# Layer norms fed one token tile at a time, activation tables set inside the stages, first transfers on GpSimd's queue

## What was changed

In every norm VectorE takes token tile 1 first and works on tile 0 between the steps of tile 1; the last two weight tiles ahead of a norm are multiplied for token tile 1 first and then for tile 0. The table of the square root is loaded by an operation on one element inside the stage ahead. ScalarE splits weight tiles between the quarters of a norm. At the start four transfers are issued by GpSimd in place of ScalarE. Mixer AB transposes its first half of the output into other memory ahead of the gate's rows. Mixer C makes GELU (in its tanh form) and the sigmoid of an exponential and VectorE operations. Below is the diff, cut to its core.

```diff
-    def split_to(self, tiles):
-        while self.S.splittable(self.half, tiles):
+    def split_to(self, tiles, stop=None):
+        while self.S.splittable(self.half, tiles) and (stop is None or self.S.halves[self.half][0] < stop):
             self.split_half(self.half)
...
-    def fed(self, n=1):
+    def split_next(self, n):
+        for _ in range(n):
+            if self.S.splittable(self.half, self.tile):
+                self.split_half(self.half)
+                self.half += 1
+    def fed(self, n=1, own=None):
         self.tile += n
-        self.split_to(self.tile)
+        self.split_to(self.tile, own and self.tile + own)
...
 class Pool(Low):
...
+    def load(self, name, dst, src):
+        sig = self.S.load(name)
+        self.eng.dma_start(dst, src).then_inc(sig.sem, sig.step((name,)))
...
+    def last_rows(self, q, k, *stats):
+        S, m0 = self.S, self.half
+        for t in (1, 0):
+            for half in range(2):
+                a = S.accs[2 * t + half]
+                for n in range(2):
+                    m = m0 + 2 * n + half
+                    self.wait_ge(S.hi, "half", m)
+                    h, l = S.split(m)
+                    if stats:
+                        sh, sl = stats[n](t)
+                    else:
+                        self.await_T(k + n, t)
+                        sh, sl = S.h_stat(k + n, t)
+                    self.mm(a, sh, h, False, False)
+                    self.low(m)
+                    self.mm(a, sh, l, False, False)
+                    ins = self.mm(a, sl, h, False, n == 1)
+                    if t == 0:
+                        self.out(ins, ("half", m), *([("rows", q, t, half)] if n else []),
+                                 *([("rows", q)] if n and half else []))
+                    elif n:
+                        self.out(ins, ("rows", q, t, half))
+        self.half += 4
+        self.tile += 2
...
-def take_quarter_act(act, S, t, k0, *name):
+def take_quarter_act(act, S, t, k0, *name, aside=False):
     b = S.bank[(*name, t, k0)]
+    to = S.aside[:, 0] if aside else S.hH[:, k0:k0 + 4]
     act.wait_ge(S.product, *name, t, k0)
-    act.cp(S.hH[:, k0:k0 + 4, 128 * t:128 * t + 128], b.rearrange("p (k t) -> p k t", k=4),
+    act.cp(to[:, :, 128 * t:128 * t + 128], b.rearrange("p (k t) -> p k t", k=4),
            (*name, "hH", t, k0), ("drained", (*name, t, k0)))
...
     def act(self, act):
         S, q = self.S, self.q
-        act.wait_ge(S.vdone, "eps")
-        act.act(S.warm, S.eps, ACT.Sqrt)
-        for t in (1, 0):
-            st = S.st[:, 32 * t:32 * t + 32]
-            act.wait_ge(S.vdone, "mu", q, t)
-            if self.residual:
+        if self.residual:
+            for t in (1, 0):
+                st = S.st[:, 32 * t:32 * t + 32]
+                act.wait_ge(S.vdone, "mu", q, t)
                 act.act(self.square, S.hrow[:, t, :], ACT.Square, bias=st[:, 2:3], accum=st[:, 1:2])
                 act.act(st[:, 3:4], st[:, 1:2], ACT.Sqrt, ("sd", q, t), bias=S.eps, scale=1.0 / 1024.0)
-            else:
+        else:
+            for t in (1, 0):
+                st = S.st[:, 32 * t:32 * t + 32]
+                act.wait_ge(S.vdone, "mu", q, t)
                 act.act(st[:, 3:4], st[:, 1:2], ACT.Sqrt, ("sd", q, t), bias=S.eps)
+        if self.held:
+            act.tile += 2
         if self.turn:
-            for t, c in self.QUARTERS:
+            for i, (t, c) in enumerate(self.QUARTERS):
+                act.split_next((1, 0, 1, 1)[i])
                 b = S.bank["hT", q, t, 4 * c]
...
             self.router(dve)
-        for t in (1, 0):
-            self.dve_mean(dve, t)
-        self.dve_scale(dve, 0)
-        self.dve_scale(dve, 1)
-        self.dve_scale(dve, 2)
+        self.dve_mean(dve, 1)
+        self.dve_first(dve, 1, 0)
+        self.dve_first(dve, 1, 1)
+        self.dve_mean(dve, 0)
+        self.dve_second(dve, 1, 0)
+        self.dve_first(dve, 0, 0)
+        self.dve_second(dve, 0, 0)
         self.dve_low(dve, 0)
-        self.dve_scale(dve, 3)
-        for i in (1, 2, 3):
+        self.dve_second(dve, 1, 1)
+        self.dve_low(dve, 1)
+        self.dve_first(dve, 0, 1)
+        self.dve_second(dve, 0, 1)
+        for i in (2, 3):
             self.dve_low(dve, i)
...
             if self.residual:
-                dve.wait_ge(S.product, "rows", q, i)
+                dve.wait_ge(S.product, "rows", q, t, i)
                 dve.stt(x, x, ALPHA, S.accs[2 * t + i], ALU.mult, ALU.add, accum=st[:, 4 + i:5 + i])
...
-    def dve_scale(self, dve, i):
-        S, q = self.S, self.q
-        t, c = self.QUARTERS[i]
+    def dve_first(self, dve, t, c):
+        S, n, sl = self.S, dve.tile, slice(512 * c, 512 * c + 512)
+        dve.wait_ge(S.land(n), "raw", n)
+        dve.stt(self.mid[:, t, sl], S.hrow[:, t, sl], S.st[:, 32 * t + 2:32 * t + 3], S.raw(n)[:, sl], ALU.add, ALU.mult,
+                *([("raw", n)] if (t, c) == (0, 1) else []))
+    def dve_second(self, dve, t, c):
+        S, q, n, sl = self.S, self.q, dve.tile + 1, slice(512 * c, 512 * c + 512)
         st = S.st[:, 32 * t:32 * t + 32]
-        n, sl = dve.tile, slice(512 * c, 512 * c + 512)
-        x, mid = S.hrow[:, t, sl], self.mid[:, t, sl]
-        dve.wait_ge(S.land(n), "raw", n)
-        dve.stt(mid, x, st[:, 2:3], S.raw(n)[:, sl], ALU.add, ALU.mult, *([("raw", n)] if i == 3 else []))
         if c == 0:
...
             dve.rcp(st[:, 16:17], st[:, 3:4])
-        dve.wait_ge(S.land(n + 1), "raw", n + 1)
-        dve.stt(x, mid, st[:, 16:17], S.raw(n + 1)[:, sl], ALU.mult, ALU.add, ("ln", q, t, c),
-                *([("raw", n + 1)] if i == 3 else []))
+        dve.wait_ge(S.land(n), "raw", n)
+        dve.stt(S.hrow[:, t, sl], self.mid[:, t, sl], st[:, 16:17], S.raw(n)[:, sl], ALU.mult, ALU.add,
+                ("ln", q, t, c), *([("raw", n)] if (t, c) == (0, 1) else []))
...
     def act(self, act):
...
         act.load("aux_ab", S.aux[:, 0:places(AB_AUX)[1]], S.dram["ab_aux"])
-        self.first.act_loads(act)
-        act.load("rt", S.rt[:, :], S.dram["router"])
         for t, k0 in self.QUARTERS:
...
     def pool(self, pool):
+        self.first.pool_loads(pool)
+        pool.load("rt", self.S.rt[:, :], self.S.dram["router"])
         pool.split_to(0)
...
             pe.row_step(k, 8, 512, "rows", "ab.o")
-        pe.rows_T = ("ab.yT",)
+        pe.rows_T, pe.aside = ("ab.yT",), True
...
         self.bias[1].written(pe)
-        for k in range(4, 8):
+        for k in (4, 5):
             pe.row_step(k, 8, 1024, "rows", 0)
+        pe.last_rows(0, 6)
...
-    def act_loads(self, act):
+    def pool_loads(self, pool):
         S = self.S
         for n in range(2):
-            act.load(f"ohm{n}", self.stage[n][0:97, :], S.dram["ohm"][n])
-        act.load("cmask", self.cmask, S.dram["cmask"])
+            pool.load(f"ohm{n}", self.stage[n][0:97, :], S.dram["ohm"][n])
+        pool.load("cmask", self.cmask, S.dram["cmask"])
...
         for t in range(2):
+            take_quarter_act(act, S, t, 0, "ab.yT", aside=True)
+        for t in range(2):
             act.wait_ge(S.vdone, "hn.v", t)
...
         act.fed(2)
-        act.wait_ge(S.product, "rows", "ab.o")
-        for t in range(2):
-            take_quarter_act(act, S, t, 0, "ab.yT")
         for t in range(2):
...
             act.act(self.bo[:, t, :], self.bo[:, t, :], ACT.Sigmoid, ("ab.o", t))
+        act.act(S.warm, S.eps, ACT.Sqrt)
         act.fed(4)
...
             take_quarter_act(act, S, t, 4, "ab.yT")
-        act.fed(4)
+        act.fed(2)
...
     def act(self, act):
...
         read_bias(act, S, 1, self.B)
+        act.act(S.warm, S.eps, ACT.Exp)
...
                 self.act_unit(act, what, n)
+        act.act(S.warm, S.eps, ACT.Sqrt)
         for t in range(2):
             take_quarter_act(act, S, t, 4, "c.yT")
-        act.fed(4)
+        act.fed(2)
...
             kv = i // 8
-            act.wait_ge(S.product, "c.h", kv)
-            act.act(self.hid[0:30, :], S.accs[1 + 2 * kv][0:30, 0:256], ACT.Gelu_apprx_tanh, ("c.hid", kv))
+            act.wait_ge(S.vdone, "c.hu", kv)
+            act.act(self.hu[0:30, :], self.hu[0:30, :], ACT.Exp, ("c.he", kv), scale=-2.0 * math.sqrt(2.0 / math.pi))
         elif what == "turn":
...
                 act.wait_ge(S.vdone, "c.g")
-                act.act(self.gat, self.gat, ACT.Sigmoid, ("c.g",))
+                act.act(self.gat, self.gat, ACT.Exp, ("c.g",), scale=-1.0)
             act.wait_ge(S.product, "c.cmp", i)
...
+                    dve.wait_ge(S.acted, "c.g")
+                    dve.ts(self.gat, self.gat, 1.0, None, ALU.add, ALU.bypass)
+                    dve.rcp(self.gat, self.gat)
...
             self.dve_windows(dve, (i - 13) // 2)
+        elif what == "press" and i % 8 == 7:
+            h, u = S.accs[1 + 2 * (i // 8)][0:30, 0:256], self.hu[0:30, :]
+            dve.wait_ge(S.product, "c.h", i // 8)
+            dve.cp(self.hid[0:30, :], h)
```

(100 more changed lines are left out.)

## The program it belongs to

```python
def first_block(x, ...):                       # mixer AB / mixer C, then a mixture of experts
    h = x
    for layer in range(2):
        y = mixer_ab(h, ...) if layer % 2 == 0 else mixer_c(h, ...)
        h = layer_norm(ALPHA * h + y, ln_g[layer, 0], ln_b[layer, 0])
        y = hier_moe(h, ...)
        h = layer_norm(ALPHA * h + y, ln_g[layer, 1], ln_b[layer, 1])
    return h

def second_block(x, ...):                      # gated linear attention + gMLP, then PEER
    h = _layer_norm(x, ln_in_g, ln_in_b)
    for l in range(2):
        h = _layer_norm(ALPHA * h + _mixer(h, ...), ln1_g[l], ln1_b[l])
        h = _layer_norm(ALPHA * h + _peer(h, ...), ln2_g[l], ln2_b[l])
    return h

# inside mixer_c, for keys and for values:   gelu(flat @ w1) @ w2
# its gates:                                 sigmoid(p + gate_b)
# the end of mixer_ab:                       sigmoid(bo) * head_norm(mlstm(...))
```

## Baseline

| | us |
|---|---|
| median of three runs | 3176.78 |
| lowest, highest | 3172.96, 3181.07 |
| the profiled execution | 3171.82 |
| its span | 3170.0 |
| TensorE busy | 2993.6 (94%) |
| VectorE busy | 2233.1 (70%) |
| ScalarE busy | 1846.2 (58%) |
| GpSimd busy | 1110.9 (35%) |

### One profiled run, no edit

How to read it: one execution, slowest core, us unless ns; L and a number is a source line. 1 busy time by engine, 2 the same in 40 slices (tenths; PEclk the granted TensorE clock), 3 DMA queues, 4 the chain that set the end, 5 groups by cost and what they waited for, 6 DMA issues and landing times.

```text
span 3170.0 us, 48369 instructions
## 1 busy us (share of the span) xinstructions
PE 2993.6 (94%) x17718; PEld 2622.2 (83%) x17718; DVE 2233.1 (70%) x3870; ACT 1846.2 (58%) x2819; POOL 1110.9 (35%) x1029
## 2 busy tenths in 40 slices
PE   6989999897999978898999999999989999999998
PEld 6768888676788867798999988887789999988886
DVE  4468999325799976599656477776579765557777
ACT  4657888344688855455555555555555555555554
POOL 3520000341100005588776500103569767620100
PEclk9989999898899989999999999999999999999999
DMA  5358999443699963356656667775346665577775
GB/s 195 121 188 326 370 373 368 134 165 116 250 370 371 367 235 107 126 182 198 189 184 184 210 230 246 239 243 187 130 132 215 186 188 182 185 239 245 239 245 196
DMA packets 204207, 701.76 MB, mean 221 GB/s; under 512 B 23554, under 2 KB 24962, under 8 KB 203716
## 3 DMA queue, kind: packets, MB, share of 16 engines
q1 hardware_dynamic: 170640, 619.07, 58.3%
q10 hardware_dynamic: 21540, 40.78, 3.5%
q0 software_dynamic: 11792, 38.81, 3.1%
HBM read 659.77 MB, written 38.80 MB: 220 GB/s over the span
## 4 chain that ended last, share of the span: by engine, by line
PE 86%; DVE 5%; POOL 3%; ACT 2%; DMA 2%; issue 1%; ACTq 1%; DVEq 0%
PE ps L572 85%; POOL splitb L524 3%; DVE hrow L105 1%; PE ps L583 1%; DVE arena L105 1%; DVE arena L95 1%; ACT splitb L497 1%; DMA rawb<-in_peer_u 1%; ACTq L509 1%; DVE hL L95 0%; DMA rawb<-in_c_T 0%; DVE arena L100 0%; ACT L159 0%; ACT arena L159 0%; DMA spill<-gb 0%
## 5 line engine op out<-in xcount | busy, mean ns | idle before, releaser
L497 ACT ACTIVATE splitb<-rawb 128x512 fp32r<-128x512 f32 x1328 | 828.7, 631 | 935.0 <-PE ps L572 731.8
L524 POOL TENSOR_TENSOR splitb<-rawb,splitb 128x512 fp32r<-128x512 f32 x616 | 828.9, 1362 | 1323.1 <-ACT splitb L497 1315.6
L572 PE MATMUL ps<-hH,splitb 128*128 128x256 f32 x5248 | 987.9, 287 | 28.9 <-POOL splitb L524 16.7
L572 PEld LDWEIGHTS ps<-hH,splitb 128*128 128x128 f32 x5248 | 837.0, 194 | 36.6 <-issue 30.5
L572 PE MATMUL ps<-splitb,hid 128*128 128x512 f32 x3444 | 790.4, 390 | 3.4 <-ACT hid L159 3.4
L524 DVE TENSOR_TENSOR splitb<-rawb,splitb 128x512 fp32r<-128x512 f32 x712 | 495.7, 715 | 406.4 <-ACT splitb L497 404.9
L572 PEld LDWEIGHTS ps<-splitb,hid 128*128 128x128 f32 x3444 | 647.4, 188 | 139.5 <-ACT hid L159 4.2
L572 PE MATMUL ps<-hL,splitb 128*128 128x256 f32 x2624 | 747.5, 285 | 0.0
L572 PEld LDWEIGHTS ps<-hL,splitb 128*128 128x128 f32 x2624 | 508.9, 194 | 0.9 <-issue 0.5
L572 PE MATMUL ps<-experts_r 128*128 128x512 f32 (+2 forms) x1364 | 341.2, 400 | 15.8 <-ACT experts_r L159 8.5
L572 PEld LDWEIGHTS ps<-experts_r 128*128 128x128 f32 (+1 forms) x1364 | 259.3, 197 | 72.0 <-ACT experts_r L159 7.5
(11 more groups left out here) (158 smaller groups left out, 3215.8 us busy)
## 6 DMA issues: line engine op xcount, KB each, us to landing
rawb<-in_peer_u SPq DMA_DIRECT2D x256, 512.0 KB, 3.7
rawb<-in_peer_v SPq DMA_DIRECT2D x256, 512.0 KB, 4.2
experts<-in_moe_gu SPq DMA_DIRECT2D x228, 512.0 KB, 5.4
experts<-in_moe_d SPq DMA_DIRECT2D x108, 512.0 KB, 5.3
rawb<-in_moe_gu SPq DMA_DIRECT2D x92, 512.0 KB, 5.3
spill<-gb ACTq DMA_DIRECT2D x128, 256.0 KB, 4.2
aux<-spill POOLq DMA_DIRECT2D x128, 256.0 KB, 4.4
rawb<-in_moe_d SPq DMA_DIRECT2D x52, 512.0 KB, 5.4
```

Source lines behind the costliest of these rows:

```text
L497: self.eng.activation(S.split(m)[0], S.raw(n)[:, off:off + w], ACT.Copy).then_inc(S.hi.sem, S.hi.step(("half", m)))
L524: self.eng.tensor_tensor(l, raw, h.bitcast(F32), ALU.subtract).then_inc(self.low.sem, self.low.step(("half", m), *([("raw", n)] if last el ...
L572: return self.eng.matmul(o, w, x, start=start, stop=stop)
```

## Expected

The prediction took TensorE to bound the span, with only its pauses to be won: 17 + 9 + 4 + 3 = 33 us off 3177, so 3144 us, between 3128 and 3160.

## Measured

Run time stayed within half a per cent, down by 0.42%.

| | before, us | changed, us |
|---|---|---|
| median (five runs each) | 3176.78 | 3162.63 |
| lowest, highest | 3172.96, 3181.07 | 3159.58, 3165.20 |
| profiled execution | 3171.82 | 3164.38 |

The ratio to before is 0.9958, with a 95% interval from 0.9945 to 0.9970 (the two medians alone give 0.9955): 13 to 14 us faster, where 33 us were forecast. The range given, 3128 to 3160, does not hold the time.

A forecast was written before the change was run, and what follows sets the result against it.

The forecast's parts named there:

- Norms: TensorE's waits for the norms' scaled rows, 61.4 us in total, shrink as tile 1 finishes earlier: 17 us.
- Start: With the first transfers issued on GpSimd, the first product starts at about 15 to 16 instead of 24.77: 9 us.
- End of mixer AB: The products there wait 4.80 us for a low part; made earlier, 4 us of it go.
- Mixers C and S: Two or three table loads fewer in C, one moved in S: 3 us together, less VectorE's added operations.
- The strongest way to the other side: Norms entered with fewer halves split: seven refills of about 3 us, 20 us more from GpSimd's issues, giving 3185 us.

## Afterwards

### Why the prediction was wrong

The forecast was 33 us off 3177 us, as a sum of four terms: 17 us in the norms, 9 us at the start, 4 us at the end of mixer AB, and 3 us in mixers C and S. The kernel became 13 to 14 us faster, so the direction was right and the size was not. The main cause is the term for the norms: by the trace they became 4.8 us shorter in place of 17. Of the 12 us that are missing there, 7.6 us are a collision of VectorE with GpSimd that the forecast did not see, and the rest are norms priced too high. Behind it come the two terms for the mixers, 7 us that did not come.

**Norms, 17 us forecast, 4.8 us by the trace.** The forecast had tile 1's sums and first scalings run under TensorE's last products, and priced this at 1.7 us for each of norms 1, 5, 6 and 7 and at 2.5 us for norms 0, 2 and 8 and for the pair 3 and 4. This price is the step that failed; it puts the splits of weight tiles between the quarters at nothing. From the last product to the fourth transposes norms 0, 1 and 2 became 1.77, 0.61 and 1.62 us shorter and the pair 3 and 4 0.95 us shorter; the last norm, to its last scaling, became 2.57 us shorter (7.11 in place of 9.68 us), as forecast. But norms 5, 6 and 7 became 1.20, 0.31 and 1.19 us longer. Together that is 4.8 us.

- The collision: the change also lets ScalarE split weight tiles between the quarters of norms 5 to 7, and GpSimd subtracts their low parts at once. A scaling on VectorE that meets such a subtraction takes 1.63 to 1.79 us in place of 0.75 us and ends 0.55 us behind GpSimd; this happened three times each in norms 5 and 7 and twice in norm 6. With these splits put behind the last quarter, all three norms took 8.91 us, from 11.73, 10.85 and 11.72 us. The Trainium skill, page "SBUF — State Buffer", section "SBUF: two separate sides", calls the port pair that VectorE and GpSimd share "an exclusive lock": the one that starts first keeps it for its whole instruction, and a VectorE operation with two SBUF inputs is among those that take it, against a GpSimd operation that reads SBUF. The traces agree: GpSimd kept its 1.26 to 1.35 us, and VectorE waited it out.
- What the collision cost in time is not shown. The splits have to be made somewhere: put behind the last quarter, they took 7.6 us off the three norms, but PEER behind norm 5 took 847.0 us in place of 844.1, and the kernel took 3165.11 us, no less than the changed one.
- The price without the collision: 1.7 us a norm lies close to what norms 5, 6 and 7 then gained (10.53 - 8.91 = 1.6 us), but in part by luck. It was made of 2.8 us of products less two subtractions of 0.69 us, which is 1.4 us, and one of these two stood ahead of the last scaling in the kernel before as well.
- The misread kernel: norms 0 and 2 were counted as norms without transposes, at 2.5 us. They transpose and split as the others do, and gained 1.6 to 1.8 us.
- Norm 1, behind the experts, gained only 0.6 us: there the mean of tile 1 is ready at 578.29, 0.7 us ahead of the last product's end at 579.0, and not 1.7 us ahead as in norm 5. Tile 0's share of the last products is shorter (half of eight that take 4.08 us, where the forecast had 2.8 us), and VectorE, behind a subtraction, begins the first sum only at 576.51.
- The pair 3 and 4: 0.95 us in place of 2.5 us. Norm 4 has to wait for all that norm 3 does, and its own order hides nothing under products; this is read from the order of the code, and no run tried it alone.

With the norms' part put alone into the kernel before, and without the splits that collide, the kernel took 3165.88 us, ratio 0.9965 (0.9953 to 0.9977): 10 to 11 us, and the stretches of its norms add up to 11 us less than before.

**Start, 9 us forecast.** The forecast had the first product start 9 us earlier once GpSimd issues four transfers in place of ScalarE, and the kernel end as much earlier. The first product did start 9.24 us earlier. The start's change alone gave a ratio of 0.9975 (0.9965 to 0.9985), 7.6 us by the medians. This term was sized right, within the interval.

**End of mixer AB, 4 us forecast, 1.5 us lost by the trace.** The step that failed: a wait of TensorE of 4.80 us ahead of the output's products was put down to the low part that came last, and taken to vanish with it. The products wait for the copies of the gate's rows out of the accumulators as well, and these stand behind all of VectorE's head norm: before they ended at 157.09, 0.9 us ahead of the product, so no more than that could be won. The two subtractions (1.49 us) were put ahead of this work, and the wait became 6.26 us. With them put back the wait was 4.82 us and the kernel took 3162.36 us, ratio 0.9960, no measurable difference.

**Mixers C and S, 3 us forecast, about nothing or a loss.** The forecast counted on two or three table loads fewer in mixer C, and one moved in mixer S. In mixer C four table loads of 1.28 us went (two in place of six from 590 to 790 us), but six VectorE operations for each of two GELUs took their place, a reciprocal of 1.74 us among them. The two waits for the hidden rows add up to 4.7 us in the kernel before, to 7.6 us with the exponential, and to 5.4 us with GELU back on ScalarE; with that the kernel took 3159.58 us, 3 us below the changed one, with overlapping intervals (0.9936 to 0.9965 against 0.9945 to 0.9970). From mixer C's first product to its last TensorE was idle for 18.6, 20.2 and 20.5 us in the three traces with the exponential, and for 16.7 to 17.5 us in the five without it, so here the loss of some 2 to 3 us is in the traces too. Each mixer S became 0.8 us shorter by the trace (from 118.6 to 117.9 and 117.8 us), at a granted clock of 0.98 and 0.97 in place of 0.96; no run shows that the moved table did it.

**The strongest way to the other side** (norms entered with fewer halves split, and the mixer held up by GpSimd's issues) was not what happened in the changed kernel: behind its norms products start 0.77 us after the fourth transposes do, and GpSimd issued the mask in 0.57 us. A refill did occur where the splits were held back altogether: behind norm 6 TensorE then waited 2.75 us for a split half.

The norms' part and the start's change together, without the early half in mixer AB, the exponential form and the colliding splits, gave a ratio of 0.9939 (0.9926 to 0.9951); the two gains measured alone add up to 0.9940, so that gains add, as forecast, held for these two. This is 6 us below the changed kernel by the medians (its interval, 0.9945 to 0.9970, overlaps a little). So of the missing 19 us about 6 us lie in the three parts left out. Which of them is not shown: each taken out by itself moved the median by about 3 us at most, up or down, within the intervals. The other 13 us were never there: norms priced too high even without collisions (17 us forecast, 11 us measured) and two terms in the mixers, 7 us, that came to nothing.

What stays open: how much of the start's 9.24 us is lost to the clock. In the profiled execution with the start's change alone the lead over before fell to 5.2 us behind mixer AB, with a granted clock from 40 to 80 us of 0.79 in place of 0.90, and was 9.0 us again behind the first experts, but the medians can't tell 7.6 us from 9 us.

### What to carry to other kernels

Before work is moved into a stretch bound by one engine, ask what that work sets off on a third engine: here ScalarE's copies were harmless, and the GpSimd subtractions that they release more than doubled the scalings they met. Ask as well where that work goes when it is moved out again: put behind the norms it made them 7.6 us shorter, and the kernel no faster. When a wait is named after its last releaser, look for what would end it next; the gain is only the distance between the two. And price each instance of a repeated stage from its own rows, as norms of nearly the same code gained anything from -1.2 to 2.6 us here.

### What the runs showed of the hardware that had not been expected

A VectorE operation with both tensors in SBUF (128x512 fp32, 0.75 us) took up to 1.79 us beside a GpSimd subtraction, while those that read PSUM kept their 0.69 us beside GpSimd: in the kernel before GpSimd is busy with three subtractions from 1315.75 to 1319.51, and VectorE's sums over PSUM take 0.69 us all the while, as these rows of before show.

```profile
1315.75 3.76 POOL L524 TENSOR_TENSOR splitb<-rawb,splitb 128x512 fp32r<-128x512 f32 x3
...
1318.35 0.69 DVE L105 SCALAR_TENSOR_TENSOR hrow<-hrow,ps 128x512 f32<-128x512 f32 x1
```

VectorE's reciprocal of 30x256 took 1.74 us where a multiplication of the same shape took 0.41 us. Issuing the mask's transfer at the start took 12.02 us on ScalarE's queue in the kernel before and 0.57 us on GpSimd's in the changed one. And the mean granted clock differs between executions: 0.974 in the profiled execution of the kernel with mixer AB's first half late (span 3152.9 us), 0.968 in that with the norms alone (3167.5 us), while the medians of these two are 3.5 us apart. A single pair of spans does not tell changes of this size apart.
